# A hybrid decoder layer on eight cores: idle products and another order of loads and vector work

**Profile.** One profiled execution on the slowest core, in us unless ns is written; L12 is line 12 of the kernel. 1 busy time (PEld: TensorE's weight loads), 2 busy tenths in 40 slices (PEclk: granted clock), 3 DMA queues, 4 the chain that ended last, 5 costly groups with the idle time before them and its releaser, 6 DMA issues.

```text
span 506.9 us, 9047 instructions; the slowest of 8 cores (504.6 to 506.9 us)
## 1 busy us (share of the span) xinstructions
PE 483.9 (95%) x3500; PEld 453.8 (90%) x3500; DVE 360.7 (71%) x676; ACT 282.7 (56%) x552; POOL 38.5 (8%) x52
## 2 busy tenths in 40 slices
PE   3799989999999999999899999899999999999995
PEld 1468989999999999999899999789898899899984
DVE  1466889989997876889967786566554454487675
ACT  3245377676755466557799757245433344554462
POOL 1000033000000000069600000000000000000000
PEclk9999999999999999999999999999999999999999
DMA  7999984799899999335597920000000000499702
GB/s 210 315 323 326 314 287 126 209 282 299 215 295 331 302 277 304 127 90 163 159 256 211 246 87 1 1 0 1 3 0 1 1 0 1 113 319 338 228 1 83
DMA packets 24370, 86.75 MB, mean 171 GB/s; under 512 B 2950, under 2 KB 3207, under 8 KB 23816
## 3 DMA queue, kind: packets, MB, share of 16 engines
q1 hardware_dynamic: 24328, 86.17, 56.2%
HBM read 83.02 MB, written 3.15 MB: 170 GB/s over the span
## 4 chain that ended last, share of the span: by engine, by line
PE 70%; DVE 12%; DMA 7%; ACT 4%; SPq 3%; issue 3%; DVEq 0%; ACTq 0%
PE psum L1536 20%; PE psum L1540 20%; PE psum L1537 19%; DVE w_lo L751 4%; DMA raw_b<-in_xt 4%; DMA raw<-in_xt 3%; PE psum L1731 3%; DVE ang L1205 2%; DVE lat L1213 2%; SPq L662 2%; PE psum L1715 2%; PE psum L1713 2%; ACT w_hi L844 1%; ACT f_hi L844 1%; PE psum L1656 1%
## 5 line engine op out<-in xcount | busy, mean ns | idle before, releaser
L1536 PE MATMUL psum<-h_lo,w_hi 128*128 128x256 f32 (+1 forms) x472 | 118.5, 288 | 0.0
L1537 PE MATMUL psum<-h_hi,w_hi 128*128 128x256 f32 (+1 forms) x472 | 117.2, 283 | 0.0
L751 DVE TENSOR_TENSOR w_lo<-raw,w_hi 128x1024 fp32r<-128x1024 f32 (+1 forms) x58 | 74.0, 1278 | 21.6 <-ACT w_hi L844 21.4
L1536 PEld LDWEIGHTS psum<-h_lo,w_hi 128*128 128x128 f32 x472 | 89.0, 189 | 0.1
L1537 PEld LDWEIGHTS psum<-h_hi,w_hi 128*128 128x128 f32 x472 | 88.8, 188 | 0.1
L1540 PE MATMUL psum<-h_hi,w_lo 128*128 128x256 f32 (+1 forms) x472 | 67.6, 285 | 0.8 <-DVE w_lo L751 0.8
L844 ACT ACTIVATE w_hi<-raw 128x1024 fp32r<-128x1024 f32 (+1 forms) x58 | 60.4, 1041 | 12.6 <-PE psum L1540 7.1
L1540 PEld LDWEIGHTS psum<-h_hi,w_lo 128*128 128x128 f32 x472 | 61.5, 188 | 1.0 <-DVE w_lo L751 1.0
L1025 ACT ACTIVATE pt_hi<-psum 128x512 fp32r<-128x512 f32 (+3 forms) x38 | 21.1, 556 | 52.5 <-PE psum L1731 52.5
L1409 DVE TENSOR_REDUCE row_max<-psum 128x1 f32<-128x512 f32 (+3 forms) x40 | 24.4, 611 | 32.9 <-PE psum L1715 20.6
L844 ACT ACTIVATE w_hi<-raw_b 128x1024 fp32r<-128x1024 f32 (+1 forms) x28 | 29.2, 1042 | 16.5 <-PE psum L1540 9.7
(11 more groups left out here) (281 smaller groups left out, 1106.5 us busy)
## 6 DMA issues: line engine op xcount, KB each, us to landing
raw<-in_w SPq DMA_DIRECT2D x45, 512.0 KB, 6.5
raw_b<-in_w SPq DMA_DIRECT2D x22, 512.0 KB, 7.1
ada_raw<-in_wada SPq DMA_DIRECT2D x16, 512.0 KB, 17.3
raw<-in_xall SPq DMA_DIRECT2D x10, 512.0 KB, 7.1
raw_f<-in_mo SPq DMA_DIRECT2D x8, 512.0 KB, 15.9
raw_f<-in_wo SPq DMA_DIRECT2D x8, 512.0 KB, 9.1
raw<-in_xt SPq DMA_DIRECT2D x7, 512.0 KB, 18.8
raw_b<-in_wada SPq DMA_DIRECT2D x6, 512.0 KB, 7.9
```

Source lines behind the costliest of these rows:

```text
L751: return eng.tensor_tensor(out_, x, hi.bitcast(F32), ALU.subtract)
L1536: pe.matmul(out_, a[0], b[1], start=start, stop=False)
L1537: pe.matmul(out_, a[0], b[0], start=False, stop=False)
```

**Old kernel.**

- time, median of 3: 508.21 us (508.02 to 508.49)
- profiled execution: 508.74 us, its span 506.9 us (cores 504.6 to 506.9)
- TensorE busy: 483.9 us, 95% of the span
- VectorE busy: 360.7 us, 71%
- ScalarE busy: 282.7 us, 56%
- GpSimd busy: 38.5 us, 8%
- loaded and stored: 86.75 MB, mean 171 GB/s
- granted clock of the cores: 0.997 to 0.999

**Reference program.**

```python
mod = c @ w_ada + b_ada;  shift, scale, gate = split(mod, 3)
h = rms_norm(x, g_pre) * (1 + scale) + shift
v, b, cc, z, q_lat, kv_lat, k_rope, b_z, gate_a, gate_b = split(h @ w_in)
y_a = (b * causal_dwconv3(cc * v) * silu(z)) @ w_conv_out
q  = rms_norm(q_lat, g_q) @ w_uq         # 8 heads, 128 + 64 rotary
kv = rms_norm(kv_lat, g_kv) @ w_ukv      # 8 heads, 128 keys + 128 values
o  = causal_attention(q, kv, rope(q), rope(k_rope))
y_b = (o * silu(b_z)) @ w_mla_out
m = sigmoid(gate_a) * y_a + sigmoid(gate_b) * y_b
x + gate * rms_norm(m @ w_out, g_post)
```

**Change tried.** The load order of the head is new, with the short rows' products moved behind the second key product and 29 products of ones with the identity set before the first two; the splits of the sixth x tile come after the last key's; the rows are normed one unit sooner; angles are spread over eight units instead of five; the levels of the key latents start behind the last gate unit and their squares follow; the scale, high, low and transpose work of the keys stands one unit later; query products do both high passes of a half before the low one; the first attention step's first group has three blocks.

```diff
--- before.py
+++ after.py
@@ -94,7 +94,7 @@
 
 
 START_LOADS = [({"x": "xt", "s": "scale", "t": "shift", "k": "kw", "o": "xo"}[w[0]], int(w[1:])) for w in
-               ("s0 k0 x0 x1 s1 s2 x2 s3 x3 s4 k1 s5 x4 s6 x5 s7 x6 t0 t1 x7 t2 o0 o1 x8 t3 t4 x9 t5 t6 x10 t7 x11").split()]
+               ("s0 k0 x0 s1 x1 s2 s3 x2 x3 x4 s4 k1 s5 s6 s7 x5 x6 t0 t1 x7 t2 o0 o1 x8 t3 t4 x9 t5 t6 x10 t7 x11").split()]
 
 
 def start_products():
@@ -105,6 +105,7 @@
 
 
 START_PRODUCTS = start_products()
+IDLE_PRODUCTS = {(0, 0): 16, (0, 1): 13}
 START_FIRST, START_LAST = {}, {}
 for _n, _k in START_PRODUCTS:
     START_FIRST.setdefault(_n, _k)
@@ -122,6 +123,10 @@
 
 def _behind(*work):
     EXTRA.setdefault(len(UNITS) - 1, []).append(work)
+
+
+LEVELED = [1, 3, 4, 6, 7, 9, 10, 12, 14]
+SQUARED = [0, 0, 3, 4, 6, 7, 9, 10, 12, 14, 16]
 
 
 def _plan():
@@ -150,6 +155,8 @@
         if stat < SB:
             TILES.append(("stat", stat))
             stat += 1
+        if j == KD - 1:
+            _behind("level", 0, LEVELED[0])
         if j in (3, 4, 6, 7):
             _unit("qrt", (j % 3, j // 6))
         if j in (1, 2, 4, 5):
@@ -157,46 +164,50 @@
     w1 += KD
     for j in range(KD):
         _unit("ya", j, ("w1", w1 + j))
-        _behind("level", 2 * j, 2 * j + 2)
+        _behind("level", LEVELED[j], LEVELED[j + 1])
         if j in (4, 6):
             _unit("kt", (j // 2 - 2, KL))
         if j >= 1:
-            _behind("square", 2 * j - 2, 2 * j)
+            _behind("square", SQUARED[j], SQUARED[j + 1])
     w1 += KD
     for pair in range(HEADS // 2):
         _unit("q", pair, ("uq", pair))
         if pair == 0:
-            _behind("square", SB - 2, SB)
-        if pair == 1:
+            _behind("level", LEVELED[KD], SB)
+        if pair < 2:
+            _behind("square", SQUARED[KD + pair], SQUARED[KD + pair + 1])
+        if pair == 2:
             _behind("mean")
-        if pair == 2:
+        if pair == 3:
             _behind("root")
-        if pair == 3:
-            _behind("scale", 0, 4)
         if pair in (0, 2):
             _unit("kt", (2 + pair // 2, KL))
     for j in range(KD):
         _unit("gb", j, ("w1", w1 + KD + j))
-        if j in (0, 3, 6):
+        if j == 0:
+            _behind("scale", 0, 4)
+        if j in (1, 4, 7):
             _behind("high", j // 3)
-        if j in (4, 7):
-            _behind("low", j // 3 - 1)
+        if j == 5:
+            _behind("low", 0)
         if j in (1, 2, 4, 5, 7):
             first = {1: 4, 2: 6, 4: 8, 5: 10, 7: 12}[j]
             _behind("scale", first, first + 2)
-        if j in (2, 3, 5, 6):
-            _unit("kt", ((j - 2) // 3, (j - 2) % 3))
+        if j in (3, 4, 6, 7):
+            _unit("kt", (j // 3 - 1, j % 3))
     for j in range(KD):
         _unit("zz", j, ("w1", w1 + j))
         if j == 0:
+            _behind("low", 1)
+        if j == 1:
             _behind("scale", 14, 16)
-        if j == 2:
+        if j == 3:
             _behind("high", 3)
             _behind("low", 2)
-        if j == 5:
+        if j == 6:
             _behind("low", 3)
-        if j in (0, 1, 3, 4):
-            _unit("kt", (2 + j // 3, j % 3))
+        if j in (1, 2, 4, 5):
+            _unit("kt", (2 + j // 4, (j - 1) % 3))
     for first in (0, HEADS // 4):
         for a in range(KL):
             for pair in range(first, first + HEADS // 4):
@@ -208,7 +219,7 @@
 _plan()
 M_A_BEHIND, GATE_B_BEHIND = ("w1", KQ + 7 * KD + 1), ("w1", KQ + 6 * KD + 5)
 POS_BEHIND = ("xt", SB - 3)
-TAB_UNITS = range(SB - 5, SB)
+TAB_UNITS = [("kv", b) for b in range(SB - 5, SB)] + [("qlat", j) for j in range(KQ)]
 W_FINAL = len(W_TILES)
 for _t in [("uv", i) for i in range(2)] + [("mo", i) for i in range(KD)] + [("wo", i) for i in range(KD)]:
     W_TILES.append(_t)
@@ -277,7 +288,8 @@
         _keys += [(_b, j, _off + j * P) for j in range(_b + 1)]
         _off += (_b + 1) * P
     CHUNKS.append(_ch)
-    GROUPS.append([_keys[i:i + 4] for i in range(0, len(_keys), 4)])
+    _cut = 4 if GROUPS else 3
+    GROUPS.append([_keys[0:_cut]] + [_keys[i:i + 4] for i in range(_cut, len(_keys), 4)])
 CHUNK_N, BANK_USE = {}, {}
 _uses = [0] * 4
 for _ch in CHUNKS:
@@ -870,15 +882,13 @@
                     act.activation(h_hi[:, k, :], h_f[:, k, :], ACT.Copy).then_inc(hhi_ready, 1)
 
             for k in range(KD):
-                if k == KD - 2:
-                    prepare(W_TILES[FIRST])
                 key_weight(k)
+            for f in range(RING):
+                prepare(W_TILES[FIRST + f])
             act.wait_ge(c_full, 3)
             for row, (first, n) in ((half_mask, HMASK_IN), (inv_f, INVF_IN)):
                 act.activation(row[:], psum[:, 7, first - D:first - D + n], ACT.Copy).then_inc(c_ready, 1)
             act.activation(k_gain[:], psum[:, 7, 0:KL], ACT.Copy).then_inc(c_ready, 1)
-            prepare(W_TILES[FIRST + 1])
-            prepare(W_TILES[FIRST + 2])
             for b in range(FIRST):
                 latent_out(b)
             for half in range(2):
@@ -1159,8 +1169,6 @@
 
             dve.wait_ge(c_ready, 2)
             for k in range(KD):
-                if k == KD - 1:
-                    prepare(W_TILES[FIRST])
                 modulation(("ada", k), KD + k)
                 dve.wait_ge(ada_done, k + 1)
                 dve.scalar_tensor_tensor(out=a_col[:, k:k + 1], in0=ada[:, KD + k:KD + k + 1], scalar=scale_b[:, k:k + 1],
@@ -1168,9 +1176,10 @@
                    .then_inc(col_step, 1)
                 if k >= 1:
                     key_low(k - 1)
+            key_low(KD - 1)
+            prepare(W_TILES[FIRST])
+            shift(0, 1)
             prepare(W_TILES[FIRST + 1])
-            shift(0, 1)
-            key_low(KD - 1)
             shift(1, 2)
             prepare(W_TILES[FIRST + 2])
             shift(2, 3)
@@ -1233,6 +1242,10 @@
                     prepare(TILES[place])
                     place += 1
                 x = bank(n)[:, 0:OWN]
+                if (kind, i) in TAB_UNITS:
+                    first = TAB_UNITS.index((kind, i))
+                    for step in range(first * TAB_STEPS // len(TAB_UNITS), (first + 1) * TAB_STEPS // len(TAB_UNITS)):
+                        angles(step)
                 if kind == "v":
                     if i == 0:
 
@@ -1338,10 +1351,6 @@
                     wait_free(dve, n)
                     dve.sem_inc(qs_step, 1)
                 elif kind == "kv":
-                    if i in TAB_UNITS:
-                        first = TAB_UNITS.index(i)
-                        for step in range(first * TAB_STEPS // len(TAB_UNITS), (first + 1) * TAB_STEPS // len(TAB_UNITS)):
-                            angles(step)
                     if i == 5:
                         tree(0)
                         tree(1)
@@ -1352,7 +1361,7 @@
                         shift(5, 6)
                     if i == 8:
                         shift(6, 8)
-                    if i == 10:
+                    if i == 9:
                         normed(0)
                         normed(1)
                 elif kind == "kt":
@@ -1548,14 +1557,16 @@
             pe.wait_ge(crow_in, 16)
             for f in range(2):
                 pe.matmul(psum[:, 5 + f, :], ones[0:1, :], rows_in[0:1, f * CH:(f + 1) * CH], start=True, stop=True).then_inc(c_full, 1)
-            pe.wait_ge(row_in, 48)
-            for a in range(KL):
-                first = GKV_IN[0] + a * P
-                pe.matmul(psum[:, 7, a:a + 1], rows_in[0:1, first:first + P], ones[0:1, 0:1], start=True, stop=True,
-                          skip_group_check=True)
-            first = HMASK_IN[0]
-            pe.matmul(psum[:, 7, first - D:ROWS - D], ones[0:1, :], rows_in[0:1, first:ROWS], start=True, stop=True,
-                      skip_group_check=True).then_inc(c_full, 1)
+            def short_rows():
+
+                pe.wait_ge(row_in, 48)
+                for a in range(KL):
+                    first = GKV_IN[0] + a * P
+                    pe.matmul(psum[:, 7, a:a + 1], rows_in[0:1, first:first + P], ones[0:1, 0:1], start=True, stop=True,
+                              skip_group_check=True)
+                first = HMASK_IN[0]
+                pe.matmul(psum[:, 7, first - D:ROWS - D], ones[0:1, :], rows_in[0:1, first:ROWS], start=True, stop=True,
+                          skip_group_check=True).then_inc(c_full, 1)
 
             def own_sums():
 
@@ -1586,6 +1597,10 @@
 
 
             for n, k in START_PRODUCTS:
+                if (n, k) == (0, 2):
+                    short_rows()
+                for _ in range(IDLE_PRODUCTS.get((n, k), 0)):
+                    pe.matmul(bank(FIRST - 1)[:, 0:P], ones[:], ident[:], start=True, stop=True)
                 if k == START_FIRST[n]:
                     pe.wait_ge(x_in[n], 16)
                 pe.wait_ge(kw_scaled, k + 1)
@@ -1597,8 +1612,10 @@
                 if n < FIRST:
                     continue
                 if n == FIRST:
+                    pe.wait_ge(c_ready, 2)
```

(13 more changed lines are left out.)

**After the run.** Run time went down by 0.76%.

The changed kernel takes 504.43 us (median of 4 runs, 504.15 to 504.55) against 508.29 us before: a ratio of 0.9924, 95% interval 0.9906 to 0.9941. That is 3.9 us less. The profiled execution of it took 504.35 us with a span of 502.0 us on its slowest core (before: 506.9 us).

What follows compares the result with a forecast made beforehand. TensorE, busy 95% of the span, was taken to bound the kernel nearly everywhere. Gains of 1.4 + 1.3 + 0.8 + 1.1 + 0.7 = 5.3 us, less 1.3 us for returning idle time, gave 504.2 us, range 502.4 to 506.6.

Steps and rivals of the forecast that it cites:

- The head: Up to the first split unit: idle products, load order and earlier last low half start it at 40.2 us, 1.4 us gained.
- The pause for normed rows: TensorE's wait for the normed rows, which move ahead of a low half: all of its 1.3 us gained.
- The low half behind the angles: TensorE's wait for a low weight half behind the rotary angles: all of its 0.8 us gained.
- The stage of gates and levels: Wait of 1.6 us for a high half, where vector work is the chain: about 1.1 us gained.
- The first attention group: Wait of 1.3 us on the first attention blocks' accumulators, released sooner by a first group of three: about 0.7 us gained.
- The 1.3 us taken off: Deduction from the summed gains: removed idle time comes back in part where loads or VectorE bind next.
- The strongest way to the other side: TensorE outruns x tiles and own rows, later waits grow, idle products delay real ones: about 509.3 us; chance of slower 0.05.

Runs made afterwards that it cites:

- another run of the same head: The changed kernel with the rotary angles of VectorE back on five units instead of eight; 506.0 us, ratio 0.9965 to the kernel before.

**Why the prediction was right in its sum, and where its terms were not.**

The main cause of the measured 3.9 us is that TensorE, which bounds the kernel, got rid of idle time and slow passes in three places: 1.54 us in the head, 1.21 us where the rotary angles had held up a low weight half, and 1.56 us at the first sums of attention (means of the eight cores, out of 4.43 us of mean span in the profiled executions). The head is the time up to the first split unit, the first product of split operands. Each of the three is shown by taking a part of the change away: without the idle products the kernel took 506.5 us, with the angles on five units 506.0 us, with a first group of four 506.5 us, against 504.4. In the head the idle products account for 1.26 us of the 1.54.

The forecast was 504.2 us (502.4 to 506.6), the result 504.43 us. The sum was right, but it was closer than its terms deserved: of five gains two were worth nothing and one was worth twice its size, so that it came this close is in part luck.

- **The head, 1.4 us forecast, 1.54 measured.** The size was right on the mean, and within the spread of one execution to the next: other kernels with the same head gained 1.02 to 1.54. The reason given was that idle products keep the early passes short; without them, six passes took 3.57 us instead of 1.88 and the first split unit started 1.26 us later. One sentence of it was loose: it called the long passes those of an engine that had stood still. Without idle products the passes of one core stay long from 15 to 24 us although TensorE works through most of that: a pass every 0.53 us, then one every 0.27 us, in the ratio of the two clock levels of 1.2 and 2.4 GHz, while the granted clock in the profile's rows reads 1.0 throughout. In another run of the same head, where the rows do read 0.50 from 20 to 23 us on one core, its weight loads come 0.54 us apart. The Trainium skill, "TensorE: Matmul & The Clock Gate", Part 1, says that "the default state is throttled, and activity releases the throttle"; the trace agrees, by passes that halve only after work. Also, the forecast had the second half of the key weights, one tile later, hold the first split unit to 40.2 us; on core 1, from which the forecast was made, it started at 39.16, with no listed pause of TensorE behind 20.88 us. The gain differs by core, 0.6 to 2.5 us; why was not followed core by core.
- **The pause for normed rows, 1.3 us forecast as a gain of its own, measured 0.0.** This term failed: it counted one core's wait as a gain of the whole, and beside the head's gain instead of within it. The stage from the first split unit to the first query latent unit took 40.92 us before and after. The 1.3 us were the slowest core's; three of the eight cores had no such pause, five had 0.5 to 1.3, which is 0.58 on the mean. And what moving the rows does is to keep the head's gain: with rows normed one unit later again, the pause came back on all cores, 0.93 us on the mean, and the first query latent unit started 1.12 us later. Without the move only some 0.4 us of the head's 1.5 would have got past that point. So these were not two terms of 1.4 and 1.3 us but one of 1.5.
- **The low half behind the angles, 0.8 us forecast, 1.21 measured.** Right in place and cause. The listed wait understates what a pause costs: passes of 0.28 us start every 0.12 us while TensorE flows, so 0.16 us of overlap are lost at each pause too. That makes some 0.9 of the 1.21 us; the rest was not looked into.
- **The stage of gates and levels, 1.1 us forecast, 0.02 measured.** This step failed. The forecast took a pause of 1.6 us as removed to two thirds. The pause did go, but half of it (1.62 to 0.82 us) went without the new plan: with the old plan of levels and squares put back and the query products left high first, it was 0.82 us; and the new plan made a pause of 1.07 us near 223 us on every core, and on some cores one of up to 1 us near 258 us. With the old plan back the kernel took 504.1 us, no more than with the new one. The 1.07 us pause has its cause in one place: the first level, moved behind the last gate unit, starts 2.34 us before the end of a GpSimd operation of 3.27 us and takes 2.62 us instead of 0.47, ahead of a low weight half that TensorE wants. Starting the levels one unit later took this pause away, left one of 0.37 us some 2 us behind, and made the stage 1.35 us shorter. The pause near 258 us stands on exactly the five cores on which ScalarE had waited 0.39 to 1.15 us for a weight load some 5 us before; there ScalarE, with a table load of 1.28 us and four scalings of 1.70 us to do, does not catch up. With the old plan put back there is no pause there on any core.
- **The first attention group, 0.7 us forecast, 1.56 measured.** The place was right, the mechanism only in part, and the size was half. The forecast had the accumulators released sooner; they are, by 0.24 us (the scaling starts 1.85 us behind the first sum instead of 2.09). What counts is that they are asked for later: the third block's first key leaves the first group and comes behind a chunk of scores, 1.4 us after the scaling has begun. So the pause of 1.3 us goes altogether, and none was left on any core.
- **The 1.3 us taken off because idle time comes back where loads or VectorE bind next.** It did, in both ways: VectorE near 223 us, and late loads near 258 us and, on the slowest core, near 55 and 60 us, where TensorE stood still for 0.61 and 0.59 us because x tiles had landed late. No core had any of these pauses before the change. The size of this deduction was a guess. The sum came out right because the two terms set too high (2.4 us together, both worth nothing) were offset by this deduction and by the attention and angle terms, 1.3 us too low together.
- **The strongest way to the other side, later waits growing by what the head gained,** is real but smaller: without idle products the stage behind the head was 0.56 us shorter, with the rows normed later the first query latent unit started 1.1 us later, and the slowest core of the changed kernel lost 1.2 us to late x tiles. The 509.3 us named for it came with no sum, and the run ended 4.9 us below. The change moved the rows so as to meet a part of it.

The order of the head's loads was part of the first term. With the old order back the first split unit started 0.41 us later and the first query latent unit did not; the kernel took 505.2 us by its median, and only 0.3 us more than the changed one by the mean span of its cores. Its share is not settled, and neither is that of the last key's low half, which now comes first: before, seven cores paused for 0.26 to 1.15 us right ahead of the first split unit, now none does, and no run put it back.

**What to carry to other kernels.**

When one engine is busy 95% of the span, its list of waits, read on every core, together with its slow passes, is the budget of any reordering. Two waits in one chain are one gain: an earlier start is worth only what the next gate lets through, so both have to be moved together. Before VectorE's work is moved, look at what GpSimd does in the new place: an operation with both inputs in SBUF lost here what was left of the GpSimd operation, so it belongs shortly before that operation's end or behind it, and one that reads PSUM can fill the time. Before a small difference is given a cause, look at how far stages that did not change differ between runs.

**What the runs showed of the hardware.**

Operations of VectorE with both inputs in SBUF were drawn out beside GpSimd operations of 3.27 and 1.91 us, and by nearly what was left of these when they started: a level from 0.47 to 2.62 us with 2.34 us left, a low weight half from 1.23 to 2.59 us with 1.50 us left and to 2.31 us with 1.23 us left. One with an input in PSUM, of 0.69 to 0.70 us, kept its length (0.70 us in the kernel without the gate level, at 220.29 us, beside the same GpSimd operation). The Trainium skill, "GPSIMD Engine Reference", section "Specifications", says that GpSimd's SBUF interfaces are shared with VectorE, with contention for its instructions that have two SBUF inputs; the trace agrees. By these numbers the loss does not grow with the operation's own length: the short level lost over four times its length, 2.15 us, since it started earliest within the GpSimd operation.

Products on data that nobody needs paid here: 29 of them took 8.4 us of TensorE time in a stretch where it had nothing else to do, and gave 1.3 us on the first split unit and about 1.6 us on the whole. They do not make it certain that the clock stays up: on 8 of 40 cores with this head it read 0.50 for a while behind 19 us, on one of them after TensorE had been busy for 0.48 of 1.70 us, and the first split unit of these 8 started 1.1 us later than that of the others.
